# Prompt attention with its dilated units first, its compression spread over more rounds, and two gate half tiles moved behind the prompt

**Profiler page.** How to read it: one execution, slowest core, us unless ns; L and a number is a source line. 1 busy time by engine, 2 the same in 40 slices (tenths; PEclk the granted TensorE clock), 3 DMA queues, 4 the chain that set the end, 5 groups by cost and what they waited for, 6 DMA issues and landing times.

```text
span 1215.5 us, 19638 instructions
## 1 busy us (share of the span) xinstructions
PE 1200.0 (99%) x6838; PEld 952.2 (78%) x6838; DVE 692.4 (57%) x1529; ACT 326.0 (27%) x737; POOL 268.9 (22%) x442
## 2 busy tenths in 40 slices
PE   9999999999999999999999999999999999999999
PEld 7787557888888766776788886888888888888887
DVE  6866264776576250150587524288778888863331
ACT  3422623445555321121221034121211211210000
POOL 3541002444445232341521200320100101000000
PEclk9999999999999999999999999999999999999999
DMA  7432474333325899996606510222222222402240
GB/s 286 169 114 87 138 266 181 106 88 102 102 77 186 262 361 316 301 373 211 244 1 242 208 55 16 70 71 86 82 78 84 87 87 70 165 10 87 95 164 18
DMA packets 83635, 174.58 MB, mean 144 GB/s; under 512 B 11377, under 2 KB 49074, under 8 KB 82642
## 3 DMA queue, kind: packets, MB, share of 16 engines
q1 hardware_dynamic: 67810, 123.79, 30.2%
q10 hardware_dynamic: 11568, 39.06, 8.8%
q0 software_dynamic: 4160, 10.49, 2.6%
HBM read 163.21 MB, written 10.09 MB: 143 GB/s over the span
## 4 chain that ended last, share of the span: by engine, by line
PE 88%; DVE 7%; ACT 1%; issue 1%; DMA 1%; SPq 0%; POOL 0%; ACTq 0%; DVEq 0%; POOLq 0%
PE ps L3024 20%; PE ps L3061 12%; PE ps L1915 10%; PE ps L1364 6%; PE ps L666 5%; PE ps L2730 5%; PE ps L2831 4%; PE ps L2743 4%; PE ps L765 4%; PE ps L1296 2%; PE ps L1282 2%; PE ps L1268 2%; PE ps L2884 1%; PE ps L658 1%; PE ps L750 1%
## 5 line engine op out<-in xcount | busy, mean ns | idle before, releaser
L3024 PE MATMUL ps<-arena 128*128 128x272 f32 x1120 | 257.1, 392 | 0.6 <-DVE arena L3393 0.6
L3024 PEld LDWEIGHTS ps<-arena 128*128 128x128 f32 x1120 | 212.7, 190 | 44.8 <-DVE arena L3393 1.0
L1915 PE MATMUL ps<-arena 128*128 128x272 f32 x512 | 122.7, 395 | 0.7 <-PE ps L2021 0.7
L3061 PE MATMUL ps<-arena 128*128 128x272 f32 x528 | 121.8, 392 | 0.0
L3061 PEld LDWEIGHTS ps<-arena 128*128 128x128 f32 x528 | 100.3, 190 | 20.7
L1915 PEld LDWEIGHTS ps<-arena 128*128 128x128 f32 x512 | 95.3, 190 | 26.4 <-issue 8.3
L1364 PE MATMUL ps<-arena 128*128 128x128 f32 (+1 forms) x768 | 92.2, 276 | 0.0
L666 PE MATMUL ps<-arena 128*128 128x272 f32 x392 | 91.6, 394 | 0.2 <-ACT arena L545 0.2
L1364 PEld LDWEIGHTS ps<-arena 128*128 128x128 f32 x768 | 88.6, 192 | 0.2
L666 PEld LDWEIGHTS ps<-arena 128*128 128x128 f32 x392 | 74.1, 190 | 16.9 <-issue 2.0
L2678 ACT ACTIVATE arena<-arena 128x560 f32<-128x560 f32 x44 | 35.3, 848 | 159.3 <-DVE arena L3408 152.5
(11 more groups left out here) (400 smaller groups left out, 1820.3 us busy)
## 6 DMA issues: line engine op xcount, KB each, us to landing
arena<-in_w_close SPq DMA_DIRECT2D x68, 512.0 KB, 3.5
arena<-in_pages_cmp SPq DMA_DIRECT2D x128, 128.0 KB, 2.1
arena<-in_past_va ACTq DMA_DIRECT2D x6, 2048.0 KB, 12.1
arena<-in_w_down SPq DMA_DIRECT2D x16, 704.0 KB, 6.4
arena<-in_past_ka ACTq DMA_DIRECT2D x6, 1792.0 KB, 11.0
arena<-in_w_close ACTq DMA_DIRECT2D x16, 512.0 KB, 7.1
arena<-in_w_proj SPq DMA_DIRECT2D x15, 512.0 KB, 3.7
arena<-in_pages_ks SPq DMA_DIRECT2D x96, 64.0 KB, 3.9
```

Source lines behind the costliest of these rows:

```text
L1915: last_one = pe.matmul(ps[:, gate_bank(q), 0:HALF], ring[:, n % CLOSE_RING, k * P:(k + 1) * P], m.h[:, k, half * HALF:(half + 1) * HALF], ...
L3024: last = pe.matmul(ps[:, bank(f, i), 0:HALF], w[:, k * P:(k + 1) * P], halved[:, rhs, k, :], start=(k == 0), stop=(k == 3))
L3061: last = pe.matmul(ps[:, down_bank(i, j), 0:HALF], w[:, k * P:(k + 1) * P], rhs[:, k, :], start=(k == 0), stop=(k == KH - 1))
```

**Starting point.**

| | us |
|---|---|
| median of 3 runs | 1216.96 |
| lowest, highest | 1216.21, 1217.86 |
| the profiled execution | 1217.52 |
| its span in the trace | 1215.5 |
| TensorE (PE) busy in the span | 1200.0 (99%) |
| TensorE weight load (PEld) busy | 952.2 (78%) |
| VectorE (DVE) busy | 692.4 (57%) |
| ScalarE (ACT) busy | 326.0 (27%) |
| GpSimd (POOL) busy | 268.9 (22%) |

**Reference program.**

```python
def layer_prompt(x, mem, W):
    qa, ka, va, qb, kvb, gb, gm = project(rmsnorm(x, W['g_mix']), pos, W)
    oa = dilated_prompt(qa, ka, va)          # three patterns: (128,1), (512,4), (2048,16)
    ob = nsa_prompt(qb, kvb, gb, W)          # gates of compressed + selected + window attention
    x = x + merge(oa, ob, gm, W)
...
def nsa_sample(qb, qpos, kvb, gb, b_pages, page_table, b_win, W):
    rows = b_pages[page_table].reshape((N, past) + b_pages.shape[2:])
    full = jnp.concatenate([rows, kvb[:, :, :4]], 1)
    kc = compress(full[:, :, 0], W['pe_cmp'][0], W['w_cmp1'][0], W['w_cmp2'][0])
    vc = compress(full[:, :, 1], W['pe_cmp'][1], W['w_cmp1'][1], W['w_cmp2'][1])
...
def merge(oa, ob, gm, W):
    pa = oa.reshape(N, L, A_WIDTH) @ W['w_br_a']
    pb = ob.reshape(N, L, B_WIDTH) @ W['w_br_b']
    g = jax.nn.sigmoid(gm)
    return (g[:, :, 0] * pa + g[:, :, 1] * pb) @ W['w_o']
```

**Modification.** The order of the units becomes all dilated units first, then selected and window ones, and the waits and slots of the output copies follow it. Five halves of the compression instead of three take two rounds, so that it ends at step 45 instead of 41. `FILL` moves from step 42 to 46, so two gate half tiles (0 and 1) instead of four stand in the prompt's last rounds, and half tiles 2 and 3 come right before half tile 4, after the prompt's last values. The load of the first dilated keys (1792 KB) and that of the first window keys (1024 KB, formerly issued by GpSimd) are issued by SyncE between the page loads of the compression, once the dilated units have let go of what they overwrite.

```diff
--- before.py
+++ after.py
@@ -373,7 +373,8 @@
     roped, tile_done = sem("roped"), sem("tile_done")
     val_full, val_out, sample_out, gate_ready = sem("val_full"), sem("val_out"), sem("sample_val_out"), sem("gate_ready")
     stored = sem("proj_stored")
-    (tiles_stored, TILES0), (m.both_ready, m.BOTH0) = (x_in[1], 16), (memv_in, 16)
+    (tiles_stored, TILES0), (m.both_ready, m.BOTH0), (m.first_window_in, m.WINDOW0) = \
+        (x_in[1], 16), (memv_in, 16), (x_in[2], 16)
     m.h_ready, m.z_full, m.z_out, m.tile_done = h_ready, z_full, z_out, tile_done
     m.val_full, m.val_out, m.sample_out, m.gate_ready, m.stored = val_full, val_out, sample_out, gate_ready, stored
     m.NJOB, m.NVAL = NJOB, NVAL
@@ -953,7 +954,7 @@
 
     at, ps = m.at, m.ps
     DIL, SLC, WIN = range(3)
-    units = [(j, kind, qt) for j in range(4) for kind in (DIL, SLC, WIN) for qt in range(QT)]
+    units = [(j, kind, qt) for kinds in ((DIL,), (SLC, WIN)) for j in range(4) for kind in kinds for qt in range(QT)]
     U = len(units)
     C = NCMP_P
 
@@ -1001,7 +1002,7 @@
     BOTH, EVEN, ODD = range(3)
     HALVES = [(s, kv) for s in range(NSEQ) for kv in range(2)]
 
-    SPREAD = (5, 9, 13)
+    SPREAD = (5, 7, 9, 11, 13)
 
     def first_step(s, kv):
         n = 2 * s + kv
@@ -1075,7 +1076,7 @@
     m.last_scores = s_index["unit", U - 1] + 1
     m.last_dilated_scores = s_index["unit", units.index((3, DIL, QT - 1))] + 1
     m.dilated_done = units.index((3, DIL, QT - 1)) + 1
-    FILL = U - 6
+    FILL = U - 2
     m.turns_done, m.units, m.FILL = len(t_users), U, FILL
 
     def on_sync(sp):
@@ -1111,6 +1112,13 @@
         for s in range(2, NSEQ):
             sp.wait_ge(proj_full, products(s - 2, 1))
             load_pages(s)
+            if s == 4:
+                sp.wait_ge(s_full, m.last_dilated_scores)
+                sp.wait_ge(copied, 4)
+                m.load_first_keys(sp)
+            if s == 5:
+                sp.wait_ge(pv_done, m.dilated_done)
+                m.load_window(sp, 0, "past_kw", m.first_window_in)
 
     def on_pool(pool):
         pool.wait_ge(m.tile_done, m.NJOB)
@@ -1287,7 +1295,7 @@
             j, kind, qt = units[i]
             pe.wait_ge(t_out, t_index["unit", i] + 1)
             if kind in (DIL, SLC) and qt == 0 and i > 0:
-                pe.wait_ge(o_out, 2 * j + (kind == SLC))
+                pe.wait_ge(o_out, j + 4 * (kind == SLC))
             for k in range(qt + 1):
                 for e in range(2):
                     half = slice(e * HD, (e + 1) * HD)
@@ -1460,12 +1468,12 @@
                 last = dve.tensor_scalar(row, row, f[:, e:e + 1], None, ALU.mult)
             last.then_inc(p_ready, 1)
 
-        def take_output(n):
-            if n % 2 == 0:
-                dve.wait_ge(pv_done, units.index((n // 2, DIL, QT - 1)) + 1)
+        def take_output(j, kind):
+            if kind == DIL:
+                dve.wait_ge(pv_done, units.index((j, DIL, QT - 1)) + 1)
             else:
-                dve.wait_ge(o_full, n // 2 + 1)
-            dve.tensor_copy(m.oa[:, (n % 2) * 4 + n // 2, 0:T], ps[:, O_BANK, :]).then_inc(o_out, 1)
+                dve.wait_ge(o_full, j + 1)
+            dve.tensor_copy(m.oa[:, 4 * (kind == WIN) + j, 0:T], ps[:, O_BANK, :]).then_inc(o_out, 1)
 
         def prompt_first():
             dve.wait_ge(proj_full, 1)
@@ -1607,7 +1615,7 @@
                 cmp_scale()
             if t >= 4 and t - 4 < U and units[t - 4][2] == QT - 1 and units[t - 4][1] != SLC:
                 j, kind, _ = units[t - 4]
-                take_output(2 * j + (kind == WIN))
+                take_output(j, kind)
 
     return on_sync, on_pool, on_act, on_pe, on_dve
 
@@ -1717,6 +1725,12 @@
                         d["past_va"][4 * g:4 * g + 4, :, 1024 * v:1024 * v + n].rearrange("n p f -> p n f"))\
             .then_inc(dil_in[u % 2], 16)
 
+    def load_window(queue, g, source, landed=win_in):
+        queue.dma_start(win[:, :, :], d[source][4 * g:4 * g + 4].rearrange("n p k -> p n k"))\
+            .then_inc(landed, 16)
+
+    m.load_window, m.load_first_keys = load_window, lambda queue: keys_unit(queue, 0, 0)
+
     def on_sync(sp):
         SP = mybir.EngineType.SP
 
@@ -1726,9 +1740,6 @@
         sp.wait_ge(m.proj_full, m.products(NSEQ - 1, 0))
         for c in range(2):
             m.load_chunk(sp, c)
-        sp.wait_ge(m.s_full, m.last_dilated_scores)
-        sp.wait_ge(m.copied, 4)
-        keys_unit(sp, 0, 0)
         for c in range(4):
             load_pages(sp, SP, 0, c, 1, "pages_ks", None if c < 2 else early_in[c - 2])
         sp.wait_ge(m.proj_full, m.products(NSEQ - 1, 1))
@@ -1758,10 +1769,6 @@
     def on_pool(pool):
         POOL = mybir.EngineType.Pool
 
-        def load_window(g, source):
-            pool.dma_start(win[:, :, :], d[source][4 * g:4 * g + 4].rearrange("n p k -> p n k"))\
-                .then_inc(win_in, 16)
-
         m.outputs_stored(pool)
         pool.wait_ge(m.proj_full, m.products(NSEQ - 1, 1))
         pool.memset(q_dil[:, :, :, :], 0.0).then_inc(q_ready, 1)
@@ -1782,11 +1789,9 @@
                     pool.tensor_copy(dst, src).then_inc(q_ready, 1)
         pool.wait_ge(m.table_in, 16)
         for g in range(2):
-            if g == 0:
-                pool.wait_ge(m.pv_done, m.dilated_done)
-            else:
+            if g == 1:
                 pool.wait_ge(win_used, 1)
-            load_window(g, "past_kw")
+                load_window(pool, g, "past_kw")
             if g == 0:
                 pool.wait_ge(m.proj_full, m.products(NSEQ - 1, 1))
                 for i in range(2, 4):
@@ -1798,7 +1803,7 @@
                     for i in range(2):
                         load_pages(pool, POOL, 1, c, i, "pages_ks")
             pool.wait_ge(win_full, g + 1)
-            load_window(g, "past_vw")
+            load_window(pool, g, "past_vw")
             for c in range(2, 4):
                 pool.wait_ge(slc_full, 4 * g + c + 1)
                 for i in range(4):
@@ -1855,7 +1860,7 @@
         for g in range(2):
             q = GATE_AT[g]
             if g == 0:
-                gates_out(4, q[1])
+                gates_out(2, q[1])
                 take_keys(g, 0)
                 keys_unit(act, g, 2)
                 take_keys(g, 1)
@@ -1923,7 +1928,10 @@
                 gate_part(q, 1)
 
         def window_scores(g):
-            pe.wait_ge(win_in, 16 * (2 * g + 1))
+            if g == 0:
+                pe.wait_ge(m.first_window_in, m.WINDOW0 + 16)
+            else:
+                pe.wait_ge(win_in, 16 * 2)
             if g == 1:
                 pe.wait_ge(slc_out, 5)
             for i in range(4):
@@ -2035,7 +2043,7 @@
             for i in range(4):
                 pe.matmul(ps[rows(i), 1, 0:P], t_cmpg[0:NCMP_S, rows(i)], m.svc[0:NCMP_S, 4 * g + i, :],
                           start=False, stop=False)
-            pe.wait_ge(win_in, 16 * (2 * g + 2))
+            pe.wait_ge(win_in, 16 * (2 * g + 1))
             for k in range(4):
                 for i in range(4):
                     last = pe.matmul(ps[rows(i), 1, 0:P], t_win[:, k, rows(i)], win[:, i, k * P:(k + 1) * P],
@@ -2057,8 +2065,8 @@
                                     m.ident[:, :])
             last.then_inc(so_full, 1)
 
-        m.end_of_prompt({m.FILL + n: (lambda n=n: gate_part(n // 2, n % 2)) for n in range(8)})
-        gates(4, GATE_AT[0][1])
+        m.end_of_prompt({m.FILL + n: (lambda n=n: gate_part(n // 2, n % 2)) for n in range(4)})
+        gates(2, GATE_AT[0][1])
         pe.wait_ge(const_in, 16 * 9)
         pe.wait_ge(q_ready, 2 + 32)
         pe.wait_ge(m.s_dve, m.s_dve_uses)
```

**Estimate beforehand.** TensorE was taken to bound the kernel, busy 1200.0 of 1215.5 us. Terms of +1.2 us (gate evictions) and -0.5 us (the rest) summed to +0.7 us, 1217.7 us; the prediction was 1217.6 us, range 1215.0 to 1220.0.

**Outcome.**

| | before | after |
|---|---|---|
| median of 5 runs, us | 1217.36 | 1221.09 |
| lowest, highest | 1216.21, 1217.86 | 1220.42, 1222.35 |
| span in the trace | 1215.5 | 1219.2 |
| TensorE busy | 1200.0 | 1199.6 |

What follows compares the result with a forecast made beforehand.

Steps and rivals of the forecast that it cites:

- TensorE bounds the kernel, no matmul is added, only waits can move: Whole kernel: TensorE busy 1200.0 of 1215.5 us at full granted clock; matmuls unchanged, so only waits can change.
- Gate half tiles 2, 3 and 4 back to back cost two exposed evictions, 0.6 us each: PSUM bank 7: TensorE must wait twice for an eviction formerly hidden behind attention work, 0.6 us each, +1.2 us in all.
- The forecast's 1.2 us: Gate half tiles 2, 3 and 4 in PSUM bank 7: two waits for evictions, estimated at 0.6 us each.
- The early loads can give back little, since TensorE hardly ever waits for a transfer: Early loads: little gain; from 196 to 600 us TensorE's listed DMA waits were only 0.2 us.
- its likeliest case: Whole kernel: no change that counts, chance 0.74, with 1217.6 us predicted.
- its strongest way to the slower side: Samples' masks, pages and gate weights land after their first scores want them: some 5 us waiting, 1222 us; slower 0.12.
- VectorE gets lighter in the crowded rounds, and the short rounds cost some cover in front of an output copy, -0.5 us for all: From 230 us: lighter VectorE, a further 0.69 us output copy, and cover lost later to two more light rounds; -0.5 us.
- the crowded rounds: Stretch from 230 to 260 us: VectorE busy 27.13 of 30 us, TensorE idle 1.75 us.
- one rival with one large wait of 5 us: Samples' masks, pages and gate weights land late for their first scores: some 5 us, giving 1222 us; slower 0.12.

**Why the prediction was wrong.**

**The main cause.** The kernel became 0.36% slower, 1217.36 to 1221.09 us, because the compression of the cached pages ends four steps later and two gate half tiles moved behind the prompt: with these two undone, and the new order of units and the two early loads kept, the kernel took 1216.51 us (ratio 0.9994, 0.9985 to 1.0004). The loss has three parts, each shown by taking it away, one after the other.

| part | us in the trace | shown by |
|---|---|---|
| second dilated keys of the samples land late | +1.6 | issuing them ahead of 16 page loads: 1219.47 us, 1.6 less |
| gate half tiles 2, 3, 4 in one PSUM bank | +1.5 | keys first and half tile 3 in another bank: 11.10 us for what took 12.61; 1218.58 us, 0.9 less, as 0.7 us came back as waits for page loads |
| short rounds of the compression (the second round of a half that takes two, with one of its three products) | +0.9 | keys first, half tile 3 in another bank, and the same number of short rounds at other steps: 1215.60 us, 3.0 less |

The last run gives back more than its 0.9 us: it removes two idle stretches of TensorE of 1.14 us each, one of which the kernel before had as well, the 0.7 us of waits for page loads, and a shorter wait for an output copy that is chance. With all three losses removed the change is worth 0.1% at best (ratio 0.9990, 0.9981 to 1.0000).

In the changed kernel's trace a stage that the change does not touch ended 0.5 us sooner, which makes 3.5 of the 3.7 us between the medians.

**TensorE bounds the kernel, no matmul is added, only waits can move: right.** Busy time stayed at 1200 us, and everything lost is waiting.

**Gate half tiles 2, 3 and 4 back to back cost two exposed evictions, 0.6 us each: right.** The trace shows two idle times of 0.49 us and 1.51 us in all against half tiles without a pause; taking them away gave 0.9 us of time. The forecast's 1.2 us lies between. The reading was sound: ScalarE's eviction starts 0.04 us after the last matmul and takes 0.40 us, and when the next matmul needs the same bank, all of that stands on TensorE's path.

**The early loads can give back little, since TensorE hardly ever waits for a transfer: right about the gain, but this is where the forecast failed most.** That there was next to no wait for DMA said nothing of how near one was, and the forecast set the price of later loads at zero in its likeliest case. The samples' masks, pages and keys all stand in SyncE's queue, whose start is tied to the compression. The queue started 7.7 us later, as forecast (about 8 us), and issues for 49 us with no pause above 1.8 us (16 loads of 64 KB take it 12.5 to 13.4 us), so the keys at its end were issued at 420.3 instead of 412.5 us. The slack was 4.3 us (landed at about 421.2, wanted at 425.5 us). TensorE wanted them at 427.5 us, 2 us later than before, so of 7.9 us of delay 1.4 us showed as a wait. The prediction had late loads as its strongest way to the slower side, but named the masks, the pages and the gate weights and put the wait at 5 us; it was the keys that stand behind them, and 1.4 us. They should have gone into the sum: queue start + issue time of everything ahead + transfer, against the time of use, all four of which are in the trace of before.

In the Trainium skill, page "DMA: Bandwidth & Descriptors", section "Issuing engines are not separate DMA queues", it says that issuing from several engines only saves the sequencer's time for issuing, "which is usually small relative to the DMA itself". For one load the trace agrees: an issue of 64 KB took SyncE 0.33 us, and the data landed 2.1 us after it. But 16 of them in line, with the reading of their page numbers between, took 12.7 us of SyncE, more than the transfer of the 1792 KB behind them (8.6 us), and it was their sum that set the time.

**VectorE gets lighter in the crowded rounds, and the short rounds cost some cover in front of an output copy, -0.5 us for all: the lost cover was right in kind but mis-sized, so the term had the wrong sign, as it measured +0.9 us.** The crowded rounds alone gave the -0.5 us: TensorE reached the scores behind them 64.8 us after its first prompt scores instead of 65.3 us. The short rounds were put at next to nothing. Before, one idle stretch of 1.14 us stood in the prompt (0.83 us before the values at 322 us, and a slower start of them); after, two did (before the values at 300.5 and 348.8 us), and the whole prompt came out 0.9 us longer; 0.2 us of that was not placed. The number of short rounds does not decide: with five of them at other steps both idle stretches were gone. Nor does the output copy, though the trace names it at the second (0.83 us): both stretches cost 1.14 us, and at the first no output copy is due. It is the round that follows. In a short round ScalarE's program evicts the compression's product ahead of exponentials and of the copy that the values wait for, 2.51 us in all, whichever tiles the round scores. If the next round scores query tiles 0 and 1, TensorE's scores beside this chain take 0.93 us and it runs dry; if it scores tiles 2 and 3, they take 1.77 us and hide the chain. The kernel before had already shown it: of its three short rounds (steps 16, 26 and 36) only the one at step 26 has a round of tiles 0 and 1 behind it, and only behind that one did an idle stretch stand. That TensorE's cover and not some other trait of the place decides is read from these traces; no run changed the cover alone.

**The range.** It ended at 1220.0 us, and 1221.09 us lies 1.1 us above. Its upper side rested on one rival with one large wait of 5 us, where three terms of 0.9 to 1.6 us with the same sign were enough.

**What to carry to other kernels.**

When a change moves the event that starts a queue of loads, work out for the last load in that queue the start, plus the issue time of all that stands ahead of it, plus its transfer, and compare with the time of use; no wait for DMA in the old trace only means that the slack was above zero. A queue of many small loads is a serial program of its own, and a large load that is wanted early belongs in front of it, as far as the small ones can wait: here they came 0.7 us late once TensorE had become faster ahead of them. When work is spread thinner over rounds, ask what TensorE has to do right behind each thin one: a chain of 2.5 us on ScalarE stayed hidden where the next round was of wide tiles, and cost 1.1 us where it was of narrow ones.

**What the runs showed of the hardware.**

An idle time of TensorE can cost more than its length. With 1.43 us of waiting for the keys the granted clock stayed at 1.00; in the kernel with gate half tile 3 in another bank and the keys left at the end of their queue, TensorE waited 6.62 us at the same place. There it was idle from 425.8 to 432.4 us, the clock fell to 0.50 at about 427 us and was back at 1.00 from 438 us on, and the instructions behind the wait took 2.3 us longer than in the changed kernel (3.21 against 1.71 us, 8.43 against 7.60 us). Taking the two waits between gate half tiles away alone thus made the kernel 5.7 us slower.

A transfer of 1792 KB took 8.6 us when two loads that other engines issue, of 1024 and 1792 KB, came 2.2 and 4.3 us behind it, and 11.9 us when they came 0.3 and 2.4 us behind it. TensorE was 1.7 us sooner in the second kernel and so released those two loads sooner. That they are what slowed the awaited one, and which of them, no run shows by itself.
